# Weight units of 16 KB runs, worked off four at a time, in a mixture-of-experts stream

**Profile.** How to read it: one execution, slowest core, us unless ns; L and a number is a source line. 1 busy time by engine, 2 the same in 40 slices (tenths; PEclk the granted TensorE clock), 3 DMA queues, 4 the chain that set the end, 5 groups by cost and what they waited for, 6 DMA issues and landing times.

```text
span 1343.4 us, 15744 instructions
## 1 busy us (share of the span) xinstructions
PE 1017.5 (76%) x6508; PEld 596.8 (44%) x6508; DVE 368.3 (27%) x629; ACT 277.8 (21%) x426; POOL 72.2 (5%) x63
## 2 busy tenths in 40 slices
PE   6999999999958696568668666865875686678543
PEld 5999999988743152124214311421431152133111
DVE  5566666686350030011003000200300030030006
ACT  4566666673220010000001000000100010010002
POOL 0011211110033000000000000000000000000002
PEclk8999999999969798778769867977886797788787
DMA  9765546486569999999999999999999999999992
GB/s 281 191 161 141 125 126 189 155 342 237 200 273 423 421 421 421 422 422 422 422 422 422 422 422 422 422 422 422 422 422 422 422 422 422 422 422 422 422 422 98
DMA packets 133876, 467.07 MB, mean 348 GB/s; under 512 B 5073, under 2 KB 72657, under 8 KB 84177
## 3 DMA queue, kind: packets, MB, share of 16 engines
q1 hardware_dynamic: 132976, 466.51, 88.5%
q10 hardware_dynamic: 864, 0.06, 0.0%
HBM read 464.45 MB, written 2.10 MB: 347 GB/s over the span
## 4 chain that ended last, share of the span: by engine, by line
DMA 48%; PE 46%; DVE 2%; SPq 2%; issue 1%; ACT 1%; POOL 0%; DVEq 0%
DMA attention<-in_w_exp_down 17%; DMA ring<-in_w_exp_down 15%; DMA attention<-in_w_exp_gate 14%; PE bank L1366 6%; PE bank L1321 5%; PE bank L1110 5%; PE bank L1111 5%; PE bank L1112 5%; PE bank L1306 4%; PE bank L1357 4%; PE bank L1139 2%; PE bank L1141 2%; PE bank L1140 2%; SPq L404 2%; DMA ring<-in_w_exp_up 2%
## 5 line engine op out<-in xcount | busy, mean ns | idle before, releaser
L1321 PE MATMUL bank<-ring,ot_arena 128*32 128x512 f32 x1536 | 244.6, 796 | 144.6 <-DMA ring<-in_w_exp_up 117.9
L1366 PE MATMUL bank<-ring,xt_arena 128*32 128x512 f32 x768 | 130.5, 841 | 106.6 <-DMA ring<-in_w_exp_down 106.6
L1321 PEld LDWEIGHTS bank<-ring,ot_arena 128*32 128x32 f32 x1536 | 63.0, 141 | 317.4 <-issue 317.2
L1110 PE MATMUL bank<-hx_r,ring_r 128*128 128x256 f32 x512 | 147.8, 289 | 0.0
L1111 PE MATMUL bank<-ln_gb_r,ring_r 128*128 128x256 f32 x512 | 144.8, 283 | 0.0
L1112 PE MATMUL bank<-hx_r,ring_r 128*128 128x256 f32 x512 | 144.7, 283 | 0.0
L1366 PEld LDWEIGHTS bank<-ring,xt_arena 128*32 128x32 f32 x768 | 34.0, 148 | 204.1 <-issue 204.1
L1306 PEld LDWEIGHTS bank<-ot_arena,hx 128*128 128x128 f32 x512 | 114.1, 310 | 18.9 <-issue 17.9
L1306 PE MATMUL bank<-ot_arena,hx 128*128 128x128 f32 x512 | 116.6, 385 | 2.7 <-DVE hx L330 2.7
L524 ACT ACTIVATE ring_r<-ring 128x2048 fp32r<-128x2048 f32 x48 | 91.5, 1907 | 42.5 <-PE bank L1141 32.4
L1110 PEld LDWEIGHTS bank<-hx_r,ring_r 128*128 128x128 f32 x512 | 98.0, 191 | 4.0 <-issue 3.0
(11 more groups left out here) (194 smaller groups left out, 1152.5 us busy)
## 6 DMA issues: line engine op xcount, KB each, us to landing
ring<-in_w_exp_up SPq DMA_DIRECT2D x62, 2048.0 KB, 29.6
ring<-in_w_exp_down SPq DMA_DIRECT2D x48, 2048.0 KB, 28.5
ring<-in_w_exp_gate SPq DMA_DIRECT2D x34, 2048.0 KB, 30.8
ring<-in_w_in SPq DMA_DIRECT2D x32, 1024.0 KB, 10.3
attention<-in_w_exp_gate SPq DMA_DIRECT2D x15, 2048.0 KB, 26.3
ln_gb<-in_w_exp_gate SPq DMA_DIRECT2D x15, 2048.0 KB, 22.0
ring<-in_w_out SPq DMA_DIRECT2D x16, 1024.0 KB, 5.5
ln_gb<-in_w_exp_down SPq DMA_DIRECT2D x8, 2048.0 KB, 30.9
```

What stands on the lines that cost most here:

```text
L1110: mm(to[:, 0:T], hi[:, k, :], x_hi[:, k, :], start=(k == 0), stop=False)
L1321: last = mm(to, xg[:, k, cols], w[u // 2][:, u % 2, DE * kk:DE * kk + DE], start=(k == 0), stop=(k == KD - 1))
L1366: last = mm(to, hid_t[:, j, cols], w[u // 2][:, u % 2, 512 * c:512 * c + 512], start=(j == 0), stop=(j == FT - 1))
```

**Old kernel.**

| what | value |
|---|---|
| time, median of 3 runs | 1344.54 us (1343.84 to 1345.64) |
| profiled execution, its time | 1345.16 us |
| profiled execution, its span | 1343.4 us |
| TensorE matmul busy | 1017.5 us (76%) |
| VectorE busy | 368.3 us (27%) |
| ScalarE busy | 277.8 us (21%) |
| read from HBM | 464.45 MB |
| chain that ended last, DMA / TensorE | 48% / 46% |
| granted TensorE clock, mean | 0.862 |

**Task.**

```python
D_MODEL = 2048; SEQ = 256
N_GROUPS = 4; EXPERTS_PER_GROUP = 8; N_EXPERTS = 32; TOP_K_IN_GROUP = 2; D_EXPERT = 512

def hierarchical_moe(h, w_rg, b_rg, w_re, b_re, w_gate, w_up, w_down):
    ...
    gates = jnp.einsum('tk,tke->te', gate_vals, jax.nn.one_hot(expert_ids, N_EXPERTS, dtype=jnp.float32))
    hid = jax.nn.silu(jnp.einsum('td,edf->tef', xt, w_gate)) * jnp.einsum('td,edf->tef', xt, w_up)
    hid = hid * gates[:, :, None].astype(hid.dtype)
    y = jnp.einsum('tef,efd->td', hid, w_down)
    return y.reshape(B, S, D)

def reference(...):
    ...
    h = _layernorm(DEEPNORM_ALPHA * h + jnp.einsum('bsc,cd->bsd', mixed, w_out[l]), ln1_g[l], ln1_b[l])
    moe = hierarchical_moe(h, ...)
    h = _layernorm(DEEPNORM_ALPHA * h + moe, ln2_g[l], ln2_b[l])
```

**Change tried.** For groups 1 to 6, a unit becomes one expert's 16 KB per partition (still 2 MB, still one DMA), in the order of experts 0 to 3 for each block of gate, up or down. TensorE works off four such units together, in 32 matmul calls in place of 16, and counts all four as used at the end. Groups 0 and 7 and the overflow rounds keep the two-expert units, and group 7 is written out behind the loop.

```diff
+    w_gate_e = w_gate[0].rearrange("(i u) (p k) f -> i u p (k f)", u=QUAD, k=KD)
+    w_up_e = w_up[0].rearrange("(i u) (p k) f -> i u p (k f)", u=QUAD, k=KD)
+    w_down_e = w_down[0].rearrange("(i u) (p j) d -> i u p (j d)", u=QUAD, j=FT)
...
+        SOLO, SOLO_END = 1, QUADS - 1
...
+            def load_solo(group, g, to, done):
+
+                b, u = divmod(g, QUAD)
+                rows, n = ((w_gate_e, w_up_e)[b % 2], b // 2) if g < GATE_UP else (w_down_e, b - GATE_UP // QUAD)
+                src = rows[ds(group, 1), u, :, 2 * n * CHUNK:2 * (n + 1) * CHUNK]
+                sp.dma_start(to.rearrange("p u n -> p (u n)"), src.rearrange("o p n -> p (o n)")).then_inc(done, 16)
...
-            def pairs(first, before):
-
-                with sp.Fori(first, QUADS) as group:
-                    for g in range(UNITS):
-
-                        sp.wait_ge(duo_used, UNITS * group + before + (g - PLACES + 1 + (g == UNITS - 1)))
-                        place, arrived, _ = later_place(0, g)
-                        load_duo(group, g, place, arrived)
-
-            pairs(1, 0)
+            def load_group(group, before, load):
+
+                for g in range(UNITS):
+                    sp.wait_ge(duo_used, UNITS * group + before + (g - PLACES + 1 + (g == UNITS - 1)))
+                    place, arrived, _ = later_place(0, g)
+                    load(group, g, place, arrived)
+
+            with sp.Fori(SOLO, SOLO_END) as group:
+                load_group(group, 0, load_solo)
+            load_group(QUADS - 1, 0, load_duo)
...
-            def quad_of_experts(i, r, place_of):
+            def quad_of_experts(i, r, place_of, solo):
...
+                def gate_up_solo(b):
+                    n, which = divmod(b, 2)
+                    w = [duo(QUAD * b + u).rearrange("p u n -> p (u n)") for u in range(QUAD)]
+                    for kk in range(8):
+                        k = 8 * n + kk
+                        if which == 0 and kk % 4 == 0:
+                            pe.wait_ge((xg_act, xg_dve)[kk // 4], 2 * i + n + 1)
+                        for u in range(QUAD):
+                            to, cols = quarter(bank[2 + which], u)
+                            last = mm(to, xg[:, k, cols], w[u][:, DE * kk:DE * kk + DE],
+                                      start=(k == 0), stop=(k == KD - 1))
+                            if kk == 7:
+                                last.then_inc(duo_used, 1)
+
+                def down_solo(n):
+                    w = [duo(GATE_UP + QUAD * n + u).rearrange("p u n -> p (u n)") for u in range(QUAD)]
+                    for jj in range(2):
+                        for c in range(4):
+                            at = CHUNK * jj + 512 * c
+                            for u in range(QUAD):
+                                to, cols = quarter(bank[4 + c], u)
+                                last = mm(to, hid_t[:, 2 * n + jj, cols], w[u][:, at:at + 512],
+                                          start=(n == 0 and jj == 0), stop=(n == 1 and jj == 1))
+                                if jj == 1 and c == 3:
+                                    last.then_inc(duo_used, 1)
+                            if n == 1 and jj == 1 and c < 3:
+                                last.then_inc(down_mm, 1)
...
+                if solo:
+                    gate_up_solo(0)
+                    gather(2)
+                    gated_transposes()
+                    gate_up_solo(1)
+                    gather(3)
+                    gate_up_solo(2)
+                    gate_up_solo(3)
...
-            quad_of_experts(0, 0, first_place)
+            quad_of_experts(0, 0, first_place, False)
             most = fullest(pe)
-            experts(0, 1)
-            overflow_rounds(pe, most, lambda r: experts(r, 0))
+            experts(0, SOLO, SOLO_END, True)
+            quad_of_experts(QUADS - 1, 0, lambda g: later_place(QUADS - 1, g), False)
+            overflow_rounds(pe, most, lambda r: experts(r, 0, QUADS, False))
```

More of the change, by code:

```diff
@@ L447, in _ @@
                 early_duo(g)
-            def pairs(first, before):
-                with sp.Fori(first, QUADS) as group:
-                    for g in range(UNITS):
-                        sp.wait_ge(duo_used, UNITS * group + before + (g - PLACES + 1 + (g == UNITS - 1)))
-                        place, arrived, _ = later_place(0, g)
-                        load_duo(group, g, place, arrived)
-            pairs(1, 0)
+            def load_group(group, before, load):
[6 more added lines that the diff above has]
+            load_group(QUADS - 1, 0, load_duo)
             def more(r):
-                pairs(0, r * (UNITS * QUADS))
+                with sp.Fori(0, QUADS) as group:
+                    load_group(group, r * (UNITS * QUADS), load_duo)
             overflow_rounds(sp, most, more)
@@ L1324, in gate_up, with gated_transposes @@
                                 last.then_inc(duo_used, 1)
+                def gate_up_solo(b):
[24 more added lines that the diff above has]
+                                last.then_inc(down_mm, 1)
+                def gated_transposes():
+                    pe.wait_ge(gated_ready, i + r + 1)
+                    for a in range(TA):
+                        last = pe.transpose(bank[1][:, P * a:P * a + P], gated[:, a, :], ident)
+                    last.then_inc(gt_mm, 1)
                 pe.wait_ge(onehot_ready, i + r + 1)
@@ L1329, in quad_of_experts @@
                 pe.wait_ge(y_added, 8 * i + AHEAD)
[L1330 to L1341, removed]
+                if solo:
[6 more added lines that the diff above has]
+                    gate_up_solo(3)
+                else:
+                    gate_up(0)
+                    gate_up(1)
+                    gather(2)
+                    gated_transposes()
+                    gate_up(2)
+                    gate_up(3)
+                    gather(3)
+                    for d in range(4, 8):
+                        gate_up(d)
                 pe.wait_ge(hid_ready, i + 1)
@@ L1360, in quad_of_experts @@
                 pe.wait_ge(gt_ready, i + 1)
-                for j in range(FT):
+                if solo:
+                    down_solo(0)
+                    down_solo(1)
+                for j in range(0 if solo else FT):
                     w = [duo(GATE_UP + 2 * j), duo(GATE_UP + 2 * j + 1)]
@@ L1373, in quad_of_experts, with experts @@
                     back(c)
-            def experts(r, first):
-                with pe.Fori(first, QUADS) as n:
+            def experts(r, first, end, solo):
+                with pe.Fori(first, end) as n:
                     group = QUADS * r + n
-                    quad_of_experts(group, r, lambda g: later_place(group, g))
-            quad_of_experts(0, 0, first_place)
+                    quad_of_experts(group, r, lambda g: later_place(group, g), solo)
+            quad_of_experts(0, 0, first_place, False)
             most = fullest(pe)
-            experts(0, 1)
-            overflow_rounds(pe, most, lambda r: experts(r, 0))
+            experts(0, SOLO, SOLO_END, True)
+            quad_of_experts(QUADS - 1, 0, lambda g: later_place(QUADS - 1, g), False)
+            overflow_rounds(pe, most, lambda r: experts(r, 0, QUADS, False))
 _INS = ["x", "rel_bias", "w_in", "gains", "sw_sinks", "w_out", "ln1_g", "ln1_b", "ln1_cols",
```

**Effect.** Change in run time: -0.76%.

The kernel takes 1334.46 us after the change (median of 4 runs, 1334.38 to 1334.98), against 1344.97 us before it in runs on the same chip. The ratio is 0.9924, with a 95% interval of 0.9906 to 0.9941.

A forecast was written before the change was run, and what follows sets the result against it. The prediction took the DMA engines to bound the kernel from group 1 on. Halving the runs would save 13 to 18 us of 716 us, cut to 12 us, with no gap from coarser release: 1332 us, between 1321 and 1346.

The forecast's parts named there:

- That DMA sets the pace from group 1 on: From group 1 on, DMA engines bound the kernel at 421 to 423 GB/s; six groups of 119 us make 716 us.
- That a run has a fixed part, and that halving the runs halves it: Weight loads of groups 1 to 6: each run costs time beyond its bytes; halving runs saves 6 to 8 ns per 8 KB.
- The size of the fixed part: Line through 8 KB and early 512 B runs: 11 to 16 ns a run, saving 13 to 18 us of 716.
- The cut to 12 us: Saving of 13 to 18 us lowered to 12 us, as the fixed part may be partly hidden behind long runs.
- That a burst for four units takes 7.4 to 13 us and makes no gap: Places come free four at a time after 7.4 to 13 us; the other four hold 20 us of loads, so no gap.
- The way to slower: Group's last load waits for first down burst; 13 us bursts, gaps of 1 to 2 us, no rate gain: 1353 us; slower 0.13.

**Why the prediction was right, and where it was off.**

The main cause of the 10 us is the number of contiguous runs that the DMA engines move. Each run (a piece read from HBM without a gap) costs one of the 16 engines about 9.6 ns besides its bytes, and the change halves the runs of six groups from 384 to 192 per engine and group, which takes a group from 119.34 to 117.46 us. It is shown by undoing the run length alone: with 8 KB runs in the changed kernel, still one expert per unit and four units worked off together, the kernel took 1346.99 us beside 1345.38 us before the change, and a group took 119.31 us. With 16 KB runs from other rows, and nothing else different from that kernel, it took 1334.48 us, as after the change. Whether the 9.6 ns pass in the engine itself or on the path behind it, no run tells apart.

One view of the kernel before bears on the size of that cost below, its early stretch of 512 B runs (windows view, DMA share and GB/s last):

```profile
34.00:67.00 33.00, 33.00 (x278) 31.76 (x277) 17.29 (x31) 18.14 (x33) 0.81 (x2) 1.00 0.75 188
```

- **That DMA sets the pace from group 1 on.** Right. The DMA share is 1.01 in every middle window of both kernels, and the six groups took 704.83 us in place of 716.05 us. Not all of these 11.2 us reach the end: group 7, whose loads did not change, took 120.72 us in place of 119.28 us, and the span is 10.7 us shorter only because this execution was also 1.25 us earlier ahead of group 1, where the work is the same. A full DMA share did not mean that nothing was to be had: it was 1.01 at 422 GB/s and at 428 GB/s alike, so the fixed part of a run counts as busy.
- **That a run has a fixed part, and that halving the runs halves it.** Right, and the theory held with 4 KB and 2 KB runs for gate and up too: the kernel took 1356.7 and 1386.7 us, where 9.6 ns a run had given 1357 and 1386 us ahead of the runs.
- **The size of the fixed part.** This is the term that was off. The prediction drew a line from the 8 KB runs to the early stretch of 512 B runs, and had 11 to 16 ns a run and 13 to 18 us in all. Between 2 KB and 16 KB the runs showed 9.4 to 9.8 ns, so 11.3 us. The weak point is the 512 B end of the line. It was taken from the DMA share: at 188 GB/s an engine moves a 512 B run every 43.6 ns, and a share of 0.75 of that is 33 ns. But the share counts some time twice: with 2 KB runs for gate and up it read 1.05 at 387 GB/s, about 4 ns too much for each run. Less these 4 ns a 512 B run takes about 29 ns, an estimate, where 9.6 ns and the bytes make 28 ns. So the 512 B runs give no clear sign of being dearer than the others, and by this estimate reading the share as time is what made the term too large. The cut to 12 us, for a part that might be hidden behind long runs, brought the sum near the 10 us measured, and that is luck: nothing shows such a hiding, as the fixed part does not shrink with longer runs from 2 KB on.
- **That a burst for four units takes 7.4 to 13 us and makes no gap.** Right. The bursts that stand on the chain of waits took 7.0 to 10.0 us (those of down 8.4 to 10.0 us), and every window of 111 us on the plateau has a DMA share of 1.01.
- **The way to slower: the group's last load waits for the first down burst, and with bursts of 13 us the queue runs empty and the kernel takes 1353 us.** The wait is real and uses up much of the reserve, but not all. In the kernel after, that load was issued at 815.19 us and landed 10.10 us later; its own transfer takes 117.46 / 24 = 4.9 us, so 5.2 us of other loads were still queued ahead. Before the change the same load was issued with 23.22 - 5.0 = 18.2 us queued ahead. The burst took 9.34 us in place of 13 us. With the run length alone undone a group took 119.31 us, as before the change, so the coarser release opened no gap in the six groups. What was overlooked is the group behind them: group 7 took 119.28 us before and 120.6 to 120.8 us in the traces of all five kernels with the change; the cause of that is open.

**What to carry to other kernels.**

Where a kernel is bound by loads, count contiguous runs as well as bytes: here a run cost about 9.6 ns of one of 16 engines, which is 3% of an 8 KB run and 1.6% of a 16 KB run, so by the same line doubling again would win half as much (an estimate). A DMA share of 1 says that the engines are occupied, not that the bytes can't flow faster, and with many short runs it reads too high to be taken as time (1.05 with 2 KB runs). Coarser units take from the reserve of queued loads (here 18.2 us fell to 5.2 us at the tightest place), so before making them, work out the last load that is issued against what is queued ahead of it.

**What the runs showed of the hardware.**

The fixed part of a run stayed nearly constant over an eightfold range of lengths, 9.4 to 9.8 ns from 2 KB to 16 KB. Taken away altogether, it leaves 117.46 us - 192 x 9.6 ns = 115.6 us for 50.33 MB, an estimate of 435 GB/s for runs without end. The Trainium skill, "DMA: Bandwidth & Descriptors", section "Where 436 GB/s comes from", puts the ceiling of the ports into on-chip memory at 435.2 GB/s. The runs here agree with that ceiling by extrapolation; the fastest kernel held 428.5 GB/s.

The Trainium skill, "DMA: Bandwidth & Descriptors", section "Specifications", names 512 B as the least transfer for line rate. The runs here differ, and the measurement decides: 2 KB runs, four times as long, gave 387 GB/s, 8 KB runs 422 GB/s and 16 KB runs 428.5 GB/s, with the DMA share full in all three.

The time from issue to landing says little about the rate. The page's DMA issues of the kernel before, of the kernel after and of the changed kernel with 8 KB runs (KB each, median us to landing):

```profile
ring<-in_w_exp_up SPq DMA_DIRECT2D x62, 2048.0 KB, 29.6
```

```profile
ring<-in_w_exp_up SPq DMA_DIRECT2D x62, 2048.0 KB, 23.5
```

```profile
ring<-in_w_exp_up SPq DMA_DIRECT2D x62, 2048.0 KB, 24.0
```

The fall from 29.6 to 24.0 us came with the units of one expert and their release four at a time, at the same run length, and there the kernel was no faster; fewer loads were queued ahead (5.2 us in place of 18.2 us at the group's last load). The step from 24.0 to 23.5 us goes with the run length, and that one was worth 12.5 us. With 2 KB runs for gate and up, in the slowest kernel of all, it was 19.6 us.
